# Last expert round added to the residual by a 0/1 product, with the rows of the other rounds fetched meanwhile

## The edit

Round 15, the last of a layer, is no longer scattered. VectorE builds five 0/1 matrices `picks` (row of the round by token of a tile), TensorE multiplies `yb` by them into PSUM, and VectorE adds the banks to `X` (`last_rows`). The fetch of `moe_out` waits for the scatters up to round 14 only. Rows of `moe_out` that no scatter writes now have to be zero, so each layer has a `moe_out` of its own and both are filled with zeros near the start (10.5 MB written). GpSimd adds `yk[1]` to `yk[0]` for tiles 1 to 4, so VectorE adds one fetched tile to `X` there instead of two. Around it: the down product of round 14 comes before the up product of round 15 (its weight tiles are loaded in that order too), nine filler matmuls there are gone, and of the 20 and 6 filler matmuls at the start of layer 1 six are left.

```diff
-    for r in range(1, NR):
+    for r in range(1, NR - 1):
         out += [(r, 0), (r, 1), (r - 1, 2)]
+    out += [(NR - 1, 0), (NR - 2, 2), (NR - 1, 1)]
...
+        def last_bank(t, h):
+            return PS[(6, 2, 4, 6, 2)[t] + h]
+        def rows_sent(l, p):
+            return 16 * ((NR // 2 - p) * (l + 1))
...  # SyncE, layer 0, after the load of tile base(0) + 5
+                    if l == 0 and q == base(0) + 5:
+                        e.wait_ge(S["cst"], 25)
+                        for m in range(DEPTH):
+                            e.dma_start(yk_drams[m].rearrange("(t p) d -> p t d", p=P), zeros.unsqueeze(1).to_broadcast((P, 2 * NT, D))
+                                        ).then_inc(S["out_st"], 16)
+                if l:
+                    e.wait_ge(S["last_ps"], NT * l)
+                else:
+                    e.wait_ge(S["out_st"], 16 * DEPTH)
                 for i in range(SPARE):
                     load_expert(i)
...  # SyncE, end of a layer (ScalarE has the same with yk[1])
+                for slot in range(RING + SPARE, RING + EXT):
+                    e.wait_ge(free[slot], 1 + max(spot[(l,) + t][1] for t in tiles if slot_of((l,) + t) == slot))
                 for i in range(2):
-                    e.wait_ge(yfree[i], 16 * (NR // 2) * (l + 1))
+                    e.wait_ge(yfree[i], rows_sent(l, i))
                 for t in range(NT):
-                    e.dma_start(yk[0][:, t, :], yk_dram[t * P:(t + 1) * P, :]).then_inc(rows_at[t], 16)
+                    e.dma_start(yk[0][:, t, :], yk_drams[l][t * P:(t + 1) * P, :]).then_inc(rows_at[t], 16)
...  # GpSimd
-                for r in range(NR):
+                for r in range(NR - 1):
                     if r + 4 < NR:
                         gather(r + 4)
                     scatter(r)
+                    if r == NR - 4:
+                        e.wait_ge(free[RING], spare_done(l))
+                        e.iota(tokno, [[1, P]], base=2048, channel_multiplier=0, allow_small_or_imprecise_dtypes=True).then_inc(S["pool_rdy"], 1)
...
+                for t in range(1, NT):
+                    e.wait_ge(rows_at[t], 16 + 32 * (l + 1))
+                    e.tensor_tensor(yk[0][:, t, :], yk[0][:, t, :], yk[1][:, t, :], ALU.add).then_inc(S["pair_rdy"], 1)
...  # VectorE
+                def last_picks():
+                    n, shape = blocks[NR - 1][0], (P, NT, P)
+                    e.wait_ge(S["pool_rdy"], 3 * (l + 1))
+                    e.tensor_scalar(pickat, rowhi[:, 0:NT], -1.0, sf[:, n:n + 1], ALU.mult, ALU.add); dr()
+                    e.tensor_tensor(picks, tokno.unsqueeze(1).to_broadcast(shape), pickat.unsqueeze(2).to_broadcast(shape), ALU.is_equal)
...
+                    if r == NR - 2:
+                        last_picks()
...
+                def last_rows(t, m):
+                    e.wait_ge(S["last_ps"], NT * m + t + 1)
+                    for h in range(2):
+                        k = slice(512 * h, 512 * h + 512)
+                        ins = e.tensor_tensor(X[:, t, k], last_bank(t, h)[:], X[:, t, k], ALU.add)
+                    ins.then_inc(S["last_sb"], 1)
+                    dr()
                 def rows_back(t, m):
-                    e.wait_ge(rows_at[t], 16 + 32 * (m + 1))
-                    e.tensor_tensor(X[:, t, :], X[:, t, :], yk[0][:, t, :], ALU.add); dr()
-                    e.tensor_tensor(X[:, t, :], X[:, t, :], yk[1][:, t, :], ALU.add).then_inc(S["x_rdy"], 1)
+                    if t:
+                        e.wait_ge(S["pair_rdy"], (NT - 1) * m + t)
+                    else:
+                        e.wait_ge(rows_at[t], 16 + 32 * (m + 1))
+                        e.tensor_tensor(X[:, t, :], X[:, t, :], yk[1][:, t, :], ALU.add); dr()
+                    e.tensor_tensor(X[:, t, :], X[:, t, :], yk[0][:, t, :], ALU.add).then_inc(S["x_rdy"], 1)
...  # VectorE, start of layer 1
+                    last_rows(0, l - 1)
                     rows_back(0, l - 1)
+                    last_rows(1, l - 1)
+                    last_rows(2, l - 1)
...
                     norm1(0, 1)
                     scaled(0)
+                    last_rows(3, l - 1)
                     rows_back(1, l - 1)
                     evac1(0)
+                    last_rows(4, l - 1)
                     rows_back(2, l - 1)
                     rows_back(3, l - 1)
...  # VectorE, end of the kernel
-                    for t in range(NT):
+                    last_rows(0, l)
+                    rows_back(0, l)
+                    for t in range(1, NT):
+                        last_rows(t, l)
                         rows_back(t, l)
...  # TensorE, start of layer 1
-                    e.wait_ge(rows_at[0], 16 + 32 * l)
-                    keep_active(20)
                     normed_tile(l, 0)
-                    keep_active(6)
+                    e.wait_ge(S["last_sb"], NT * (l - 1) + 3)
+                    keep_active(6, 5)
                     qkv_tile(0)
+                    e.wait_ge(S["last_sb"], NT * l)
                     normed_tile(l, 1)
...  # TensorE, rounds
                     turn(r)
+                    if r == NR - 2:
+                        down(r)
                     if r + 1 < NR:
                         up(r + 1, 1)
                     if r + 2 < NR:
                         rows_in(r + 2)
-                    if r == NR - 2:
-                        keep_active(9)
-                    down(r)
+                    if r != NR - 2:
+                        down(r)
...
+                def last_round(t):
+                    if t >= 3:
+                        e.wait_ge(S["last_sb"], NT * l + t - 2)
+                    for h in range(2):
+                        ins = e.matmul(last_bank(t, h)[:], picks[:, t, :], yb[:, 1, 512 * h:512 * h + 512], start=True, stop=True)
+                    ins.then_inc(S["last_ps"], 1)
+                e.wait_ge(S["y2_sb"], NR * (l + 1))
+                for t in range(NT):
+                    last_round(t)
```

More of the change, by code:

```diff
@@ L154, in build @@
         h2_dram = nc.dram_tensor("moe_in", (NTOK, D), F32, kind="Internal").ap()
-        yk_dram = nc.dram_tensor("moe_out", (2 * NTOK, D), F32, kind="Internal").ap()
+        yk_drams = [nc.dram_tensor(f"moe_out{l}", (2 * NTOK, D), F32, kind="Internal").ap() for l in range(DEPTH)]
         X = sb("X", [P, NT, D])
@@ L264, in build @@
         yk = (view(0, NT, D), view(NT * D, NT, D))
+        zeros = spare[:, 0, 0:D]
+        picks = spare[:, 0, 0:NTOK].rearrange("p (t n) -> p t n", t=NT)
+        tokno, pickat = spare[:, 0, D:D + P], spare[:, 0, D + P:D + P + NT]
         LATER = INU * SLOT
@@ L285, in build @@
         split_at = (nrow2, CAT[:, 4, :])
-        names = ("ld_rope ld_par ld_g1 ld_rows ld_g2 ld_modc cst bar silu_c mod_ps mod_st ld_cond ld_modb fill_ps fill_sb parts_ps parts_sb u_free x_rdy x_added sq_rdy xn_ready xT_ps hT_a hT_d "
-                 "pj_ps pj_sb dt_pe dt_act z_rdy ch_ps ch_sb ch_a pads conv_rdy convs_rdy xt_ps xt_sb uconv qk_rdy qkT_ps qkT_sb "
+        names = ("ld_rope ld_par ld_gates ld_rows ld_modc cst bar silu_c mod_ps mod_st ld_cond ld_modb fill_ps fill_sb parts_ps parts_sb x_rdy x_added sq_rdy xn_ready xT_ps hT_a hT_d "
+                 "pj_ps pj_sb dt_pe dt_act z_rdy ch_ps ch_sb ch_a pool_rdy conv_rdy convs_rdy xt_ps xt_sb uconv qk_rdy qkT_ps qkT_sb "
                  "att_s att_m att_den att_f att_fs att_exp att_pt ptc_a ptc_d att_pv att_o kv_st dt_dve cum_ps "
@@ L292, in build @@
                  "chosen soft_y m_rdy rank_ps slot_ps "
-                 "xgT_ps xgT_sb gu_ps sgate_rdy hh_rdy hhT_ps hhT_sb y2_ps y2_sb wslot_ps tables_rdy out_st")
+                 "xgT_ps xgT_sb gu_ps sgate_rdy hh_rdy hhT_ps hhT_sb y2_ps y2_sb tables_rdy out_st "
+                 "last_ps last_sb pair_rdy")
         S = {n: sem(n) for n in names.split()}
@@ L345, in cnd, with spare_done @@
             return 0 if t == 0 else 1
+        def last_bank(t, h):
+            return PS[(6, 2, 4, 6, 2)[t] + h]
+        def spare_done(l):
+            return 1 + max(spot[(l,) + tile][1] for tile in tiles_used() if slot_of((l,) + tile) == RING)
+        def rows_sent(l, p):
+            return 16 * ((NR // 2 - p) * (l + 1))
         def out_bank(n):
@@ L433, in _ @@
                     load_q(q)
+                    if l == 0 and q == base(0) + 5:
[7 more added lines that the diff above has]
+                    e.wait_ge(S["out_st"], 16 * DEPTH)
                 for i in range(SPARE):
                     load_expert(i)
-                e.wait_ge(S["u_free"], l + 1)
+                e.wait_ge(S["pool_rdy"], 3 * l + 2)
                 for i in range(SPARE, EXT):
@@ L448, in _ @@
                 load_expert(SPLIT)
-                e.wait_ge(S["slot_ps"], 2 * (l + 1))
+                e.wait_ge(S["slot_ps"], 3 * l + 2)
                 for i in range(SPLIT + 1, PLACES - 1):
@@ L460, in _ @@
                 some = e.value_load(ovn[0:1, 0:1], min_val=0, max_val=NOVF)
```

(70 more changed lines are left out.)

## The computation

```python
x = x + g1 * mix
x = x + g2 * hierarchical_moe(rms_norm(x, norm2) * (1 + sc2) + sh2, lp)

# hierarchical_moe: 32 experts in 4 groups, each token goes to the best 2 of one group
y[slot] = (silu(xb @ wg[e]) * (xb @ wu[e])) @ wd[e]     # 1024 -> 256 -> 1024
out[n] = sum over k in (0, 1) of w[n, k] * y[slot[n, k]]
```

## Where the time went without the edit

| what | value |
|---|---|
| device time, median of three (lowest, highest) | 1370.3 us (1366.48, 1371.94) |
| span of the profiled execution | 1371.0 us |
| TensorE matmul, busy | 1178.8 us (86%) |
| VectorE, busy | 705.8 us (51%) |
| GpSimd, busy | 107.3 us (8%) |
| last `yb` of layer 0 / of layer 1 written, at | 686.4 us / 1345.2 us |
| first add of fetched rows to `X`, layer 0 / layer 1, begins at | 695.42 us / 1353.59 us |
| last add of fetched rows to `X`, layer 1, ends at | 1367.1 us |
| float32 matmul, 128x512 out of 128x128 weights (L2101), mean of one | 592 ns |

### One profiled run, no edit

One profiled execution on the slowest core, in us unless ns is written; L12 is line 12 of the kernel. 1 busy time (PEld: TensorE's weight loads), 2 busy tenths in 40 slices (PEclk: granted clock), 3 DMA queues, 4 the chain that ended last, 5 costly groups with the idle time before them and its releaser, 6 DMA issues.

```text
span 1371.0 us, 20293 instructions
## 1 busy us (share of the span) xinstructions
PE 1178.8 (86%) x7544; PEld 661.7 (48%) x7544; DVE 705.8 (51%) x1651; ACT 280.5 (20%) x700; POOL 107.3 (8%) x167
## 2 busy tenths in 40 slices
PE   5999999889987888897869999998899689799681
PEld 2555544554552544554424554555445455356350
DVE  3355877785376232232362677877744743233124
ACT  1210043661121000000022013347311110000000
POOL 2000000001002110111000000000010011112100
PEclk9999999999988998999989999999999679899896
DMA  9421101248459999999960211014482599999996
GB/s 374 165 78 50 62 31 39 95 170 317 174 193 413 414 419 420 419 419 420 408 261 10 88 60 62 1 62 193 186 322 86 207 410 417 419 419 418 419 395 247
DMA packets 59762, 334.58 MB, mean 244 GB/s; under 512 B 10672, under 2 KB 10672, under 8 KB 27404
## 3 DMA queue, kind: packets, MB, share of 16 engines
q1 hardware_dynamic: 43776, 290.54, 52.3%
q0 software_dynamic: 14448, 37.50, 7.2%
q10 hardware_dynamic: 1440, 5.24, 1.0%
HBM read 320.31 MB, written 25.51 MB: 252 GB/s over the span
## 4 chain that ended last, share of the span: by engine, by line
PE 50%; DMA 17%; SPq 13%; DVE 8%; issue 5%; ACT 3%; DVEq 2%; PEld 1%; POOL 0%; ACTq 0%; PEldq 0%; POOLq 0%
PE bank L1802 13%; SPq L392 11%; PE bank L2101 10%; PE bank L1733 9%; DMA ring<-in_stream 9%; DMA U<-in_stream 5%; PE bank L2223 4%; PE bank L2256 3%; PE bank L1677 2%; SPq L390 2%; DMA U<-moe_out 1%; DVE U L1293 1%; PE bank L1890 1%; PE bank L1916 1%; SPq L429 1%
## 5 line engine op out<-in xcount | busy, mean ns | idle before, releaser
L1802 PE MATMUL bank<-HT,ring 128*128 128x512 f32 (+1 forms) x640 | 175.4, 435 | 2.0 <-issue 2.0
L2223 PE MATMUL bank<-ring,HT 128*32 128x256 f32 (+2 forms) x800 | 146.5, 433 | 34.5 <-DMA U<-in_stream 23.7
L2223 PE MATMUL bank<-U,HT 128*32 128x256 f32 (+2 forms) x992 | 153.0, 416 | 18.2 <-DMA ring<-in_stream 10.8
L1733 PE MATMUL bank<-ring,HT 128*128 128x512 f32 x320 | 147.3, 602 | 2.9 <-ACT HT L664 1.4
L1802 PEld LDWEIGHTS bank<-HT,ring 128*128 128x128 f32 x640 | 97.3, 191 | 79.7 <-issue 79.7
L2223 PEld LDWEIGHTS bank<-U,HT 128*32 128x32 f32 (+2 forms) x992 | 88.0, 137 | 57.3 <-issue 39.0
L1136 DVE SCALAR_TENSOR_TENSOR U<-U,prm 128x655 f32<-128x655 f32 x120 | 107.9, 899 | 7.8 <-issue 0.6
L2223 PEld LDWEIGHTS bank<-ring,HT 128*32 128x32 f32 (+2 forms) x800 | 80.1, 142 | 61.6 <-issue 46.7
L2101 PE MATMUL bank<-ring,HT 128*128 128x512 f32 x240 | 106.3, 592 | 0.0
L894 ACT ACTIVATE HT<-bank 128x256 f32<-128x256 f32 x32 | 12.3, 384 | 417.0 <-PE bank L2223 417.0
L1593 DVE TENSOR_TENSOR HT<-bank,HT 128x256 f32<-128x256 f32 x32 | 13.6, 425 | 161.7 <-ACT HT L894 161.7
(11 more groups left out here) (390 smaller groups left out, 1691.0 us busy)
## 6 DMA issues: line engine op xcount, KB each, us to landing
ring<-in_stream SPq DMA_DIRECT2D x142, 1024.0 KB, 13.4
U<-in_stream SPq DMA_DIRECT2D x72, 1024.0 KB, 25.2
spare<-in_stream SPq DMA_DIRECT2D x24, 1024.0 KB, 25.6
RAB<-in_stream SPq DMA_DIRECT2D x14, 1024.0 KB, 24.4
U<-in_stream SPq DMA_DIRECT2D x14, 512.0 KB, 19.3
CAT<-in_stream SPq DMA_DIRECT2D x14, 512.0 KB, 21.6
RAB<-mod_rows POOLq DMA_DIRECT2D x12, 512.0 KB, 7.5
moe_in<-CAT POOLq DMA_DIRECT2D x10, 512.0 KB, 3.4
```

The costliest lines, as they stand in the source:

```text
L1733: ins = e.matmul(bank[:], HT[:, k, t * P:(t + 1) * P], wide(q, k), start=(k == 0), stop=(k == KD - 1))
L1802: ins = e.matmul(out, wt(q)[:, k, P * (n % 2):P * (n % 2) + P], HT[:, k, lo:lo + w], start=(k == 0), stop=(k == KD - 1))
L2223: ins = e.matmul(PS[2 + p][s, FF * j:FF * j + FF], xgT[:, p, k, s], w, start=(k == 0), stop=(k == KD - 1))
```

## Timing with the edit

New time over old: 1.0074, so slower.

The changed kernel takes 1382.77 us (median of six, 1378.42 to 1385.53) beside 1371.58 us for the kernel before (median of six): ratio on record 1.0074, 95% interval 1.0055 to 1.0093 (the quotient of the two medians would be 1.0082). It is slower by 10 to 11 us.

A forecast was written before the change was run, and what follows sets the result against it. With the last scatter off the path, VectorE was taken to end last. From 1370.3 us, 6 us off layer 1 and 3 us off layer 0 gave 1361.3, say 1361.5 us (1355 to 1367.5).

The forecast's parts named there:

- The swap gains about nothing because the weights arrive in the same rhythm: Last two rounds: putting round 14's down product before round 15's up product changes the time by about nothing.
- The fetch starts 6 to 10 us earlier: Both expert ends: the fetch starts at round 14's landing, some 6 to 10 us earlier.
- Layer 1 ends 16 us after the last `yb` instead of 22: End of layer 1: one product, ten PSUM adds and six fetched-row adds take 16 us, not 22, saving 6 us.
- GpSimd's sums keep ahead: End of layer 1: condition for the 6 us saving, that GpSimd's four sums stay ahead of VectorE.
- the 13.6 us of layer 1's fetch: End of layer 1: a fetch said to hold the chain for 13.6 us while nothing computes.
- Layer 0 gains 3 us after the last `yb`: End of layer 0: net gain 3 us, or 6 us if the first fetched pair is there at once.
- five adds off VectorE: End of layer 0: VectorE is rid of five adds of 1.23 us each.
- TensorE's missing filler eats 2 us in the gap: Gap at layer 0's end: without its filler, TensorE's clock standing at 0.50 can eat 2 us.
- The zeros cost nothing: Near the start: writing 10.5 MB of zeros, 25 us, falls at 60 to 80 us on idle DMA engines, costing nothing.

## Review

### Why the prediction was wrong

The forecast was 1361.5 us (1355 to 1367.5), 9 us faster; measured were 1382.77 us, 0.74% slower. Of these 21 us, single profiled executions show 12.8 in the last two rounds of both layers (up to the last `yb`, the weighted rows of round 15), where the forecast had no change, 4.8 between the last `yb` of layer 0 and the start of layer 1, and 4.4 behind the last `yb` of layer 1. The first part is the loss against the kernel before; the other two are, for the most part, the gain that did not come.

**The swap gains about nothing because the weights arrive in the same rhythm.** This step failed, and it is the main cause of the loss. The change put round 14's down product before round 15's up product on TensorE but left VectorE's program as it was, in which the gating of round 15 (the step between its up and its down product) comes before the weighting of round 14. With the up product last, that gating comes late (683.3 us in layer 0). Round 14's down product had ended by 674.5 us, but VectorE sat idle for 13.1 us until that gating, and the building of the 0/1 matrices, the weighting of round 14 and the copy for round 15's down product follow it in order. TensorE waits 3.9 us for the copy, its granted clock falls from 1.00 to 0.50, and the 16 matmuls of the down product take 5.69 us in layer 0 and 6.69 us in layer 1 instead of 3.7. The last `yb` is 7.8 us later in layer 0 and 5.0 us later in layer 1, counted from the gating of round 14. Of the 7.8 us, 3.5 lie between the product ahead and round 15's down product (5.3 us instead of 1.8), 2.0 in that down product, 1.7 in the up product at a low clock, and 0.6 in later weights. Two runs show it: with only VectorE's order mended (round 14 weighted before round 15 is gated, the 0/1 matrices built one round earlier) the kernel took 1372.18 us, ratio 0.9997 (0.9979 to 1.0016) to the kernel before; and the kernel before with only the swap took 1382.94 us, ratio 1.0072 (1.0049 to 1.0095), as slow as the whole change, though its rounds lose less (4.0 and 2.6 us). The weights do arrive in the same rhythm (within 0.6 us in layer 0); the forecast checked the DMA stream and not the program order of the engine that works between the two products.

**The fetch starts 6 to 10 us earlier.** Failed by the same cause: round 14's scatter is issued at 689.2 us, behind the late weighting, and the fetch at 692.7 us; in the kernel before the scatter of round 15 had landed at 690.3. Counted from the gating of round 14, the fetch left 1.3 us later than before in layer 0 and 2.5 us earlier in layer 1. With VectorE's order mended it left 6.1 and 9.1 us earlier, as forecast; but in layer 0 its first pair then took 8.5 us to land instead of 5.1, so the first add of fetched rows began only 2.7 us earlier (what slowed the fetch is not shown). With the swap undone the rounds were as short as before, but in layer 0 the fetch left only 3.3 us behind the last `yb`, and the kernel took 1380.13 us: there the early fetch needs the swap, and the swap needs VectorE to follow it.

**Layer 1 ends 16 us after the last `yb` instead of 22.** It took 20.4 us. The ten adds out of PSUM were sized about right (0.68 us each, forecast 0.75). The first product took 2.1 us to be ready, not 1.2. The main miss is the six adds of fetched tiles: 11.7 us instead of 7.4. They took 2.0 to 3.2 us where a sum on GpSimd ran beside them, not 1.23: "GpSimd's sums keep ahead" was asked, whether they hold up VectorE was not. Nor were the 13.6 us of layer 1's fetch, which the forecast took for time in which nothing computes, free to win: in the kernel before VectorE's adds began 2.6 us into them.

**Layer 0 gains 3 us after the last `yb`.** It lost 1.9 us: from there to the transposes of tiles 1 and 2 in layer 1 it took 30.4 us instead of 28.6. `X` tile 0 was ready after 6.0 us instead of 11.6, so 5.6 us were gained there, but the first normalization and the two tiles' PSUM adds ahead of it (2.67 us) gave them back: the normalized tile 0 was there after 18.5 us instead of 16.4. The forecast's sum also took five adds off VectorE where the change takes four (tile 0 keeps both), 1.2 us too much. The timeline of VectorE and GpSimd in the changed kernel:

```profile
704.42 2.34 POOL L671 TENSOR_TENSOR U<-U 128x1024 f32<-128x1024 f32 x1 [0.19 <-DMA U<-moe_out]
704.52 0.15 DVE L980 TENSOR_SCALAR sm<-sm 128x1 f32<-128x1 f32 x1 [0.18 <-issue]
704.75 0.15 DVE L970 TENSOR_SCALAR sm<-sm 128x1 int32<-128x1 int32 x1
704.98 0.15 DVE L971 TENSOR_SCALAR sm<-sm 128x1 int32<-128x1 int32 x1
705.21 1.57 DVE L973 TENSOR_TENSOR sm<-sm 128x1 f32<-128x1 f32 x1
706.85 0.16 DVE L974 SCALAR_TENSOR_TENSOR sm<-sm 128x1 f32<-128x1 f32 x1
706.99 2.34 POOL L671 TENSOR_TENSOR U<-U 128x1024 f32<-128x1024 f32 x1 [0.22 <-DMA U<-moe_out]
707.09 2.25 DVE L975 SCALAR_TENSOR_TENSOR sm<-sm 128x1 f32<-128x1 f32 x1
...
709.83 2.34 POOL L671 TENSOR_TENSOR U<-U 128x1024 f32<-128x1024 f32 x1 [0.50 <-DMA U<-moe_out]
709.88 2.29 DVE L975 SCALAR_TENSOR_TENSOR sm<-sm 128x1 f32<-128x1 f32 x1
```

Three steps of one element in each partition take 1.57, 2.25 and 2.29 us instead of 0.16, some 5.6 us in all, and each ends with the sum beside it (706.8, 709.3, 712.2). The Trainium skill, page "SBUF — State Buffer", section "Who interferes with whom", says that the port pair which the two engines share is an exclusive lock, that a VectorE instruction with two SBUF inputs contends for it with a GpSimd instruction that reads SBUF, and that the order of issue decides which of them waits. This trace agrees: the three slow steps have two inputs and began behind a sum, and the three steps with one input that ran beside the first sum shown took their 0.15 us. Without the sums, VectorE doing both adds, the kernel took 1380.90 us, ratio 1.0048 (1.0032 to 1.0063): the lockout is real, but with the adds that the sums save its net cost is about a third of the loss by the ratios (0.0026 of 0.0074) and a sixth by the medians, and the two intervals overlap.

**TensorE's missing filler eats 2 us in the gap.** There the clock cost about 0.9 us: the eight transposes of tile 0 ran at 0.50 and took 1.94 us instead of 1.09. It cost more in the rounds, to which the forecast gave nothing: 2.0 and 3.0 us in the two down products that follow the wait for the copy, and 1.7 us in layer 0's up product of round 15. Ahead of that product TensorE waited 3.0 us for weights; in the kernel before it waited 0.9 us there and 0.5 us ahead of the next product, as the nine filler matmuls, which the change takes away, filled 2.1 us between the two.

**The zeros cost nothing.** Right, though they began earlier than forecast: the DMA engines moved 418 GB/s from 33 to 60 us instead of 230, and idled again by 75 us. The two writes of 5 MB were issued from 33 us on and took 35.1 us to land, TensorE was busy for all of 60 to 80 us, and the times of ScalarE's instructions lie within 1 us of those of the kernel before up to 240 us.

**And without the mistake?** With VectorE's order mended the product and the early fetch bring nothing that can be measured (0.9997; 0.9992 without the sums). So the order explains the loss, but only about half of the 21 us by which the forecast missed; the rest is the gain that the two ends of the layers did not give. The time that the last scatter and the fetch had on the path is filled by five tiles' adds out of PSUM: in layer 1 the first fetched rows were added 8.4 us after the last `yb` in the kernel before, and product and ten PSUM adds take 2.1 + 6.4 us. With the order mended layer 1 ends 21.3 us (21.6 without the sums) after the last `yb` instead of 22.0; the way from layer 0's last `yb` to the transposes of tiles 1 and 2 is 30.0 us (29.7) instead of 28.6.

### What to carry to other kernels

When two products change places on TensorE, the engines that work between them need the same change of order: read every in-order engine's program at that place, because one late operation in it holds all behind it, and a stream that arrives in the same rhythm says nothing of that. Moving the end of a path to another engine is worth only what that engine has free there: here ten PSUM adds filled what the scatter had left. Giving VectorE's work to GpSimd saves little while VectorE runs two-input steps beside it; where VectorE reads PSUM or waits such sums should cost less, but no run here tried that.

### What the runs showed of the hardware

- GpSimd's add of two 128x1024 float32 tiles took 2.34 us where VectorE added no SBUF tiles beside it, VectorE's 1.23 us: 1.9 times. The Trainium skill, page "GPSIMD Engine Reference", section "Engine selection", puts two-input operations at about twice VectorE's time; the trace agrees. Beside VectorE's adds GpSimd's took 3.2 us on average.
- TensorE's granted clock fell to 0.50 within a round after short waits: behind a wait of 3.9 us the same matmul took 1.06 us instead of 0.59 (688 to 691 us, 1351.7 to 1356.5 us), while a wait of 0.52 us left it at 0.59. Between the two the same wait did both: behind 3.0 us the up product of round 15 ran at 0.61 with VectorE's order mended (5.38 us), and at 1.00 with the sums taken out as well (3.7 us).
- A scatter of 128 rows landed in 2.7 to 3.0 us at the ends of both layers of the kernel before, where the DMA engines moved 94 to 97 GB/s meanwhile. In layer 0 the scatter of round 14 took 7.2 us with the swap undone (321 GB/s in the first 2.5 us, 164 over all) and 7.7 us with VectorE's order mended (402 GB/s).
